# Token-major gates and branch projections in an attention block: 512 weight columns moved in each product

## The diff under test

The gate weights are loaded as halves of 512 rows by 512 columns. Each gate pair is computed with tokens on the partitions: 128 tokens of the input are held and 512 weight columns moved, into two banks (one for each half of the tokens), which stay open over two chunks; ScalarE takes the tanh from the banks, and VectorE's sums are gone. Banks of this stage are placed by a table. The branch projections are turned round in the same way. The sum of the three branches is then token-major, so TensorE transposes it (`merge_turned`, four transposes into one bank), and ScalarE and VectorE split it from that bank. The output projection goes by halves of the tokens, with the four transposes of the sum between, and the split of the first projection weights stands earlier on VectorE.

```diff
+ATT_BANKS = (((0, 1), (2, 3, 4, 5), (6, 7, 0, 2), 3),
+             ((4, 5), (1, 6, 7, 0), (2, 3, 4, 1), 6),
+             ((7, 0), (5, 2, 3, 4), (1, 6, 7, 5), 2))
...
-        bank(f"m{L}", [6, 8, 7, 9, 10, 11])
-        for f in range(4):
-            his.take(f"merged{L}", f)
+        bank(f"m{L}", [6, 8, 7, 9])
+        bank(f"mt{L}", [0], True)
+        bank(f"m{L}", [10, 11])
+        bank(f"mt{L}", range(1, 4), True)
...
-                parts += [(c, [columns(of("w_in"), c * 256)]) for c in range(9, 21)]
+                parts += [(9 + n, [half(of("w_in"), 9 * 256 + n // 2 * 512, n % 2)]) for n in range(12)]
...
                 def gates(ns):
                     for n in ns:
-                        if 3 < n < 10:
-                            two_sums(slots[f"w_in{L}", 9 + n], [banks[f"g{L}", (n, j)] for j in range(2)])
-                        else:
-                            two_tiles(slots[f"w_in{L}", 9 + n], banks[f"g{L}", n])
+                        u, p = slots[f"w_in{L}", 9 + n], n // 2
+                        if n % 2 == 0:
+                            gate_banks[p] = [open_bank(banks[f"g{L}", n + tt]) for tt in range(TT)]
+                        arrived(u)
+                        for tt in range(TT):
+                            half_rows(u, gate_banks[p][tt][0], tt, n % 2, gate_banks[p][tt][1])
+                        freed(u)
...
                     o, end = open_bank(banks[f"m{L}", 4 * b + f])
-                    for j in range(2):
-                        for k in ks:
-                            w, c = tall(slots[f"w_p{L}", k // 2].r), (2 * f + j) * P
-                            product(o[:, j * S:(j + 1) * S], lambda i: w[i][:, k % 2, c:c + P],
-                                    lambda i: yT1[i][:, k, :], k == ks[0], k == ks[-1],
-                                    end if (j, k) == (1, ks[-1]) else None)
+                    for k in ks:
+                        w = tall(slots[f"w_p{L}", k // 2].r)
+                        product(o[:, :], lambda i: yT1[i][:, k, tt * P:(tt + 1) * P],
+                                lambda i: w[i][:, k % 2, h * 512:(h + 1) * 512], k == ks[0], k == ks[-1],
+                                end if k == ks[-1] else None)
+
+                def merge_turned(f):
+
+                    wait(V["merge_added"], L * 4 + (f + 1))
+                    o, end = open_bank(banks[f"mt{L}", f])
+                    for j in range(4):
+                        mm(o[:, j * P:(j + 1) * P], mrg[:, f, j * P:(j + 1) * P], None, inc=end if j == 3 else None,
+                           transpose=True)
...
-                for f in range(1, 4):
-                    merged(2, f)
+                merged(2, 1)
+                merge_turned(0)
+                merged(2, 2)
+                merged(2, 3)
...
-                project(f"w_out{L}", 4, mrgs, lambda c: pe.wait_ge(V["merged"], L * 4 + (c + 1)), turned)
+                us = [slots[f"w_out{L}", c] for c in range(4)]
+
+                def out_rows(c, tt, end=None, between=None):
+                    wait(V["merged"], L * 4 + 2 * (c // 2) + tt + 1)
+                    acc_rows(us[c], lambda i: mrgs[i][:, 2 * c:2 * c + 2, :], tt, c == 0, c == 3, end, between)
+
+                arrived(us[0])
+                out_rows(0, 0)
+                merge_turned(1)
+                arrived(us[1])
+                out_rows(1, 0)
+                merge_turned(2)
+                out_rows(0, 1, slot_free[us[0].r])
+                arrived(us[2])
+                out_rows(2, 0)
+                merge_turned(3)
+                arrived(us[3])
+                out_rows(3, 0, V["acc_full"])
+                out_rows(1, 1, slot_free[us[1].r])
+                out_rows(2, 1, slot_free[us[2].r])
+                out_rows(3, 1, V["acc_full"], ((0, 0), turned))
+                freed(us[3])
...
                 divisors(0)
-                gate_sums(4)
-                gate_sums(5)
                 scores(1)
...
-                gate_sums(8)
                 y_low(1)
-                gate_sums(9)
+                weights.through(slots[f"w_p{L}", 0])
                 scores(3)
...
                 gated(1, 3)
-                lo_merged(0)
                 weights.through(slots[f"w_out{L}", 1])
                 added(1)
+                lo_merged(0)
                 gated_last(2)
+                summed(2)
+                added(3)
+                weights.through(slots[f"w_out{L}", 2])
                 lo_merged(1)
-                summed(2)
-                weights.through(slots[f"w_out{L}", 2])
+                weights.through(slots[f"w_out{L}", 3])
                 lo_merged(2)
-                added(3)
-                weights.through(slots[f"w_out{L}", 3])
                 lo_merged(3)
```

More of the change, by code:

```diff
@@ L136, in use, with take @@
         self.width, self.at = width, at
-    def take(self, *key, weight=1):
-        r = self.at % self.width
-        self.at += 1
+    def take(self, *key, weight=1, r=None):
+        if r is None:
+            r = self.at % self.width
+            self.at += 1
         u = self.named[key] = Use(r, self.uses[r], self.fills[r] + weight, len(self.made))
@@ L186, in plan, with gate, placed @@
             bank(f"qkv{L}", [(c[0], tt) for tt in range(len(c))])
[L188 to L194, removed]
+        def gate(ns, rs=()):
+            slot(f"w_in{L}", [9 + n for n in ns])
+            placed(f"g{L}", [2 * (n // 2) + tt for n in ns if n % 2 == 0 for tt in range(TT)], rs)
+        def placed(name, ns, rs, hi=False):
+            for n, r in zip(ns, rs):
+                banks.take(name, n, r=r)
+                if hi:
+                    his.take(name, n)
+        gate([0, 1], (0, 1))
+        gate([2], (6, 7))
+        placed(f"qk{L}", range(7), (0, 1, 2, 3, 4, 5, 0))
         if L == 0:
-            bank("par", [0])
+            placed("par", [0], (1,))
         gate([3])
[L198 to L207, removed]
+        placed(f"s{L}", range(4), (2, 3, 4, 5))
+        for g, (pair, pt, sc, y) in enumerate(ATT_BANKS):
+            gate([4 + 2 * g, 5 + 2 * g], pair)
+            placed(f"pt{L}", range(4 * g, 4 * g + 4), pt)
+            placed(f"s{L}", range(4 * g + 4, 4 * g + 8), sc)
+            placed(f"y{L}", [g], (y,), True)
+        placed(f"s{L}", range(16, 20), (3, 4, 0, 1))
+        gate([10, 11], (6, 7))
+        placed(f"pt{L}", range(12, 16), (5, 3, 4, 0))
+        placed(f"y{L}", [3, 4], (1, 2))
         banks.use(NSUM, f"att{L}")
@@ L477, in build @@
         bank_read = [sem(f"bank_read{r}") for r in range(NBANK)]
-        names = ("gate_summed rot_summed rot_ready ident_loaded first_loaded first_hi first_lo loaded gain_loaded pos_loaded x_loaded0 x_loaded1 rows_loaded grows_loaded tok_loaded zeroed angles_ready softplus_in softplus_exp lam_in lam_exp "
+        names = ("rot_summed rot_ready ident_loaded first_loaded first_hi first_lo loaded gain_loaded pos_loaded x_loaded0 x_loaded1 rows_loaded grows_loaded tok_loaded zeroed angles_ready softplus_in softplus_exp lam_in lam_exp "
                  "x_squared var_ready std_ready xn_ready qk_squared qk_var qk_std c_scaled roped_ab roped_c "
@@ L1061, in _ @@
                         token_pair([slots[f"w_in{L}", n] for n in c], [banks[f"qkv{L}", (c[0], tt)] for tt in range(TT)])
+                gate_banks = {}
                 def gates(ns):
                     for n in ns:
-                        if 3 < n < 10:
-                            two_sums(slots[f"w_in{L}", 9 + n], [banks[f"g{L}", (n, j)] for j in range(2)])
-                        else:
-                            two_tiles(slots[f"w_in{L}", 9 + n], banks[f"g{L}", n])
+                        u, p = slots[f"w_in{L}", 9 + n], n // 2
[5 more added lines that the diff above has]
+                        freed(u)
                 def window_head(i):
@@ L1151, in merged @@
                     ks = ((0, 1), (2, 3, 4, 5), (6, 7))[b]
+                    h, tt = divmod(f, TT)
                     o, end = open_bank(banks[f"m{L}", 4 * b + f])
-                    for j in range(2):
-                        for k in ks:
-                            w, c = tall(slots[f"w_p{L}", k // 2].r), (2 * f + j) * P
-                            product(o[:, j * S:(j + 1) * S], lambda i: w[i][:, k % 2, c:c + P],
-                                    lambda i: yT1[i][:, k, :], k == ks[0], k == ks[-1],
-                                    end if (j, k) == (1, ks[-1]) else None)
+                    for k in ks:
[9 more added lines that the diff above has]
+                           transpose=True)
                 in_sbuf(f"y{L}", [0])
@@ L1661, in gate @@
                          func=ACT.Tanh, scale=0.5)
-                def gate_out(n):
-                    act.wait_ge(V["gate_summed"], L * 6 + n - 3)
-                    A(gat[:, 2 * n:2 * n + 2, :], gat[:, 2 * n:2 * n + 2, :], ACT.Tanh, scale=0.5)
                 def turned(g):
@@ L1683, in _ @@
                 gate_split(3)
+                gate_split(4)
```

(30 more changed lines are left out.)

## The program it belongs to

```python
h = rms_norm(x, attn_norm[i])
proj = h @ w_in[i]                       # 2304 columns for q, k, v, then 3 * 1024 gate columns
qa, ka, va, qb, kb, vb, qc, kc, vc, gates = jnp.split(proj, SPLIT_POINTS, axis=-1)
ya = moba_attention(...); yb = sliding_window_sink_attention(...); yc = differential_attention(...)
g = jax.nn.sigmoid(gates.reshape(B, S, N_BRANCH, D))
merged = g[:, :, 0] * (ya @ w_pa[i]) + g[:, :, 1] * (yb @ w_pb[i]) + g[:, :, 2] * (yc @ w_pc[i])
x = x + merged @ w_out[i]
```

## The kernel as it stood

| | before |
|---|---|
| median of 3 runs | 2064.87 us (2064.67 to 2065.03) |
| the profiled execution's own time | 2064.94 us |
| its span in the trace | 2063.1 us |
| TensorE (PE) busy | 2047.0 us, 99% of the span, 11,155 matmuls |
| VectorE (DVE) busy | 1540.6 us, 75% |
| ScalarE (ACT) busy | 1053.7 us, 51% |
| GpSimd (POOL) busy | 170.5 us, 8% |
| chain that ended last | PE 94%, DVE 3%, DVEq 1%, ACT 1% |
| granted TensorE clock | 0.9 or more of full speed in all 40 slices |

### Profiler output for the unedited kernel

How to read it: one execution, slowest core, us unless ns; L and a number is a source line. 1 busy time by engine, 2 the same in 40 slices (tenths; PEclk the granted TensorE clock), 3 DMA queues, 4 the chain that set the end, 5 groups by cost and what they waited for, 6 DMA issues and landing times.

```text
span 2063.1 us, 26974 instructions
## 1 busy us (share of the span) xinstructions
PE 2047.0 (99%) x11155; PEld 1756.8 (85%) x11155; DVE 1540.6 (75%) x1704; ACT 1053.7 (51%) x1236; POOL 170.5 (8%) x94
## 2 busy tenths in 40 slices
PE   8999999999999999999999999999999999999998
PEld 7988888898988888778888988888888888788887
DVE  6888899789978767676766797666876667567665
ACT  5574655456556555455433665445644344455432
POOL 3001121020112105000000000000000005000000
PEclk9999999999999999999999999999999999999999
DMA  8544555564455556555655665655366656455653
GB/s 279 174 138 168 183 197 186 182 200 143 143 186 198 189 175 195 178 184 175 213 185 181 191 204 181 207 188 156 131 204 206 197 182 206 143 188 180 214 194 102
DMA packets 244739, 377.67 MB, mean 183 GB/s; under 512 B 14101, under 2 KB 179210, under 8 KB 244618
## 3 DMA queue, kind: packets, MB, share of 16 engines
q1 hardware_dynamic: 244474, 375.42, 55.3%
q10 hardware_dynamic: 144, 0.52, 0.1%
HBM read 374.87 MB, written 1.05 MB: 182 GB/s over the span
## 4 chain that ended last, share of the span: by engine, by line
PE 94%; DVE 3%; DVEq 1%; ACT 1%; DMA 0%; issue 0%; SPq 0%; ACTq 0%
PE bank L738 47%; PE acc L738 44%; PE bank L736 2%; DVE slot_lo L2069 1%; DVEq L2064 1%; ACT slot_hi L1536 1%; PE acc L736 0%; DMA tab<-in_attn_norm 0%; DVE arena L2326 0%; DVEq L2328 0%; DVE arena L2158 0%; ACT split L1553 0%; DVE arena L2445 0%; DVE arena L2398 0%; DVE arena L2484 0%
## 5 line engine op out<-in xcount | busy, mean ns | idle before, releaser
L2069 DVE TENSOR_TENSOR slot_lo<-slot,slot_hi 128x2048 fp32r<-128x2048 f32 (+1 forms) x343 | 789.7, 2309 | 268.4 <-ACT slot_hi L1536 267.4
L1536 ACT ACTIVATE slot_hi<-slot 128x2048 fp32r<-128x2048 f32 (+1 forms) x343 | 650.3, 1904 | 379.0 <-DMA slot<-in_mlp_w 311.3
L738 PE MATMUL acc<-slot_hi,split 128*128 128x512 f32 x2236 | 711.8, 392 | 1.7 <-DVE split L2428 0.8
L738 PE MATMUL bank<-split,slot_hi 128*128 128x512 f32 (+1 forms) x2292 | 536.2, 366 | 0.3 <-ACT arena L1531 0.3
L738 PEld LDWEIGHTS acc<-slot_hi,split 128*128 128x128 f32 x2236 | 420.2, 188 | 90.0 <-issue 1.8
L738 PEld LDWEIGHTS bank<-split,slot_hi 128*128 128x128 f32 x2292 | 403.7, 189 | 62.0 <-issue 1.5
L738 PE MATMUL acc<-slot_lo,split 128*128 128x512 f32 x1118 | 436.0, 390 | 0.0
L738 PE MATMUL bank<-split,slot_lo 128*128 128x256 f32 x2022 | 320.7, 282 | 0.0
L738 PEld LDWEIGHTS bank<-split,slot_lo 128*128 128x128 f32 x2022 | 290.8, 191 | 17.1
L738 PEld LDWEIGHTS acc<-slot_lo,split 128*128 128x128 f32 x1118 | 210.3, 188 | 40.8 <-issue 1.0
L738 PE MATMUL bank<-slot_hi,split 128*128 128x512 f32 (+1 forms) x804 | 219.0, 381 | 0.4 <-ACT split L1553 0.3
(11 more groups left out here) (249 smaller groups left out, 1541.0 us busy)
## 6 DMA issues: line engine op xcount, KB each, us to landing
slot<-in_mlp_w SPq DMA_DIRECT2D x128, 1024.0 KB, 5.4
slot<-in_ret_w_in SPq DMA_DIRECT2D x48, 1024.0 KB, 5.2
slot<-in_w_up SPq DMA_DIRECT2D x40, 1024.0 KB, 5.1
slot<-in_w_in SPq DMA_DIRECT2D x37, 1024.0 KB, 5.3
slot<-in_w_down SPq DMA_DIRECT2D x22, 1024.0 KB, 4.9
slot<-in_ret_w_o SPq DMA_DIRECT2D x16, 1024.0 KB, 4.9
slot<-in_lru_w_in SPq DMA_DIRECT2D x10, 1024.0 KB, 5.2
slot<-in_w_out SPq DMA_DIRECT2D x8, 1024.0 KB, 4.9
```

Of the source, the lines that this page charges most:

```text
L738: i = nc.tensor.matmul(o, w, m, start=start, stop=stop)
L1536: A(whi[u.r][:, 0:u.cols], raw[u.r][:, 0:u.cols], ACT.Copy).then_inc(slot_hi[u.r], 1)
L2069: TTO(wlo[u.r][:, 0:u.cols], raw[u.r][:, 0:u.cols], f32(whi[u.r][:, 0:u.cols]), ALU.subtract)\
```

## Forecast, written ahead of the run

TensorE, 99% busy, was taken as the bound. Per layer, 2.0 us saved less 1.6 of merge wait left 0.4, about 0.8 with the earlier split: 1.6 us in all, giving 2063.3 us, range 2059.8 to 2066.2.

## Measured

The edit cost 0.96% of the run time.

| | before | after |
|---|---|---|
| median of 5 runs | 2064.76 us (2064.67 to 2065.03) | 2084.53 us (2082.16 to 2087.61) |
| ratio | 1 | 1.0096 (95% interval 1.0085 to 1.0107) |
| the profiled execution's own time | 2064.94 us | 2087.61 us |
| its span | 2063.1 us | 2085.8 us |
| PE busy, matmuls | 2047.0 us, 11,155 | 2051.9 us, 10,611 |

The kernel became 19.8 us slower, where 1.6 us faster was forecast. The profiled execution of after is the slowest of its five: it took 22.7 us longer than the profiled one of before, so the waits read from it are those of a slow execution.

What follows compares the result with a forecast made beforehand.

Steps and rivals of the forecast that it cites:

- That nets to 2.0 us off each layer: Gates, branch projections and transposes: the products' savings less the added transposes take 2.0 us off each layer.
- the end of the merge: Merge: TensorE waits longer for the first low half, 1.5 to 3 us a layer, 2.0 likeliest, less 0.4 falling away.
- hold up the softmax: Softmax: banks placed by hand delay it; with a merge wait of 4 us this gives about 2068 us.
- the slower case: Whole kernel: softmax held up and merge wait grown to 4 us, about 2068 us; slower by over 0.2%, chance 0.07.
- 2.6 us a layer off the gates: Gate chunks: twelve chunks of 24 wide products cost 65.3 us per layer, so about 2.6 us go.
- 1.2 off the branch projections: Branch projections: 192 narrow products become 96 wide ones, 23.0 to 21.8 us per layer.
- 1.8 for the transposes: Merged sum: four groups of four transposes, about 0.45 us each with the switch, add 1.8 us per layer.
- The 0.4 us a layer: VectorE: splitting the first projection weights earlier wins time, raising the net saving from 0.4 to about 0.8 us per layer.
- A later wait: After the merge: later waits have time to spare because the output projection is spread by token halves; no loss counted.

## Looking back

### Why the prediction was wrong

**The main cause: a bank that was not yet empty.** TensorE writes each sum into a bank, and the kernel lets it start a new sum there only after another engine has copied out the old one. The first pair of gate chunks was placed by hand into banks 0 and 1. Bank 1 still held the last q/k/v pair, which ScalarE copies out only after the head statistics. TensorE stood for 6.8 us in one layer and 5.3 in the other, and then ran at half clock (granted 0.50, that is 1.2 GHz) for some 6 us each time, losing about 2.9 us more. With the pair moved to banks 3 and 4 and nothing else changed, the kernel took 2068.7 us in place of 2084.5. That is 15.8 of the 19.8 us by which the change was slower.

**The step that failed.** The prediction worked out the gates' saving and let it arrive in full: "That nets to 2.0 us off each layer". It then looked for a new wait only at the end of the merge, and named the hand-placed banks merely as something that might "hold up the softmax", in the slower case. Who holds banks 0 and 1 when the first gate opens them was not followed back, so a wait at the start of the gates was put at nothing; it measured 6.8 and 5.3 us, and about 2.9 us of half clock behind each. It could have been read beforehand: in the profile of before, ScalarE starts to copy the last q/k/v pair at 68.6 us, over 5 us after TensorE starts on the gates at 63.1:

```profile
63.14 0.40 PE L738 MATMUL bank<-split,slot_hi 128*128 128x256 f32 x2
68.58 1.19 ACT L1655 ACTIVATE arena<-bank 128x256 f32<-128x256 f32 x4
```

The ring had handed the gates bank 3, and the copy was harmless.

**The arithmetic of the products was right.** Forecast were 2.6 us a layer off the gates, 1.2 off the branch projections, and 1.8 for the transposes. Read in the second layer of a kernel that has the change, but with the first gate pair in free banks and one VectorE split put later: a pair of gate chunks that had been two-bank sums took 11.02 us against 11.30; all gate stages together, with the q/k/v products ahead of them, came out 2.7 us shorter, of which 0.25 is a wait between softmax steps that fell away. The stage from the first branch projection to the next norm's first turning was 1.03 us longer, of which 0.45 is more waiting for the low halves; so the transposes cost more than the projections save by 0.6 us, as forecast (1.8 - 1.2). The 0.4 us a layer that the prediction added for the earlier split of the first projection weights had no row behind it, and no run tested it.

**The wait at the merge was over-estimated.** The output projection cannot start before VectorE has the low half of the first part of the merged sum, and VectorE has a weight split, a gated product and an addition to do ahead of it. A wait of 1.5 to 3 us a layer was forecast there, 2.0 likeliest; 0.9 was measured, against 0.4 before. The order was as forecast, and the term that was mis-sized is the split: it took 2.28 us, not the 3.38 of the trace before. This time GpSimd's addition beside it was the one that took longer (3.28 us against 1.67).

**A later wait was said to have time to spare, and had none.** The prediction held that spreading the output projection by token halves left slack. But the first output-weight chunk is now freed only after its second token half; the up-projection chunk that takes its slot lands at 201.0 us, and VectorE splits it ahead of the addition that begins the next norm. TensorE waited 2.0 us for the normalised rows in each layer, and in the profiled execution it again ran at half clock behind each of these waits. With the split moved behind the first half of that norm, on top of the free banks, the kernel took 2065.2 us, 3.5 us less.

**Why even the mended kernel is no faster than before** (ratio 1.0002, interval 0.9993 to 1.0012). Free banks and the later split together undo the loss, to within the noise, yet only 0.2 us of the gain is left in the second layer: from the last turning ahead of its q/k/v products to the turning back of the up-projection it took 197.8 us against 198.1. The arithmetic and the softmax wait that fell away save about 2.1 us there together (2.7 - 0.6); 0.45 goes to the longer wait at the merge, 0.85 to a wait for the second half of the normalised rows, and about 0.5 into the two turnings of the normalised rows, whose eight transposes take 1.27 and 1.32 us against 1.03; that they catch up with VectorE's rows fits this, but was not tested. VectorE ends both waits. In the first layer the same stretch became longer, 203.4 us against 202.3: the 0.45 and 0.85 us are lost there too, and TensorE, which came to the turning of q and k earlier than before, had to wait 0.8 us for VectorE, whose rows were ready 0.6 us later than before; why they were later was not tested.

**The clock.** Behind the gaps of 6.8 and 5.3 us the granted clock was 0.50, that is 1.2 GHz, and after some 6 us of products it was back at 1.00, that is 2.4 GHz. With TensorE kept busy by products that nobody reads, through the same waits, the clock stayed whole and the kernel took 2080.5 us in place of 2084.5. The Trainium skill, "TensorE: Matmul & The Clock Gate", Part 1 (The HAM clock gate), says that an idle TensorE falls to 1.2 GHz and sustained work brings back 2.4. The trace agrees on the two levels and on the order.

### What to carry to other kernels

When buffers that went round in a ring are placed by hand, list for each new place who wrote it last and when its reader finishes by the trace, not only who uses it next; here the costliest place was the first one, at the seam to the stage that still goes by the ring. A wait that the profile gives to "issue" may be a bank whose reader is late: look for the copy that ends at that moment on the other engines. On a kernel whose main engine is 99% busy, a saving of 2 us a layer is used up by one new wait of that length.

### What the runs showed of the hardware

A wait cost more than its length. The gaps of 6.8 and 5.3 us were each followed by about 6.1 us at half clock, some 2.9 us more. After shorter waits the outcome was not the same each time: behind a wait of 2.0 us in the profile of the change the granted clock was 0.51 for 3.5 us (in the other layer, behind the same wait, 0.61 over 4.4 us), while behind waits of 2.6 and 2.0 us in the profile of the kernel with the first gate pair in free banks it stayed at 1.00. The five runs of the change lay 5.5 us apart and those of the kernel before 0.4; that this spread comes from the clock fits their mean granted clocks (0.994 and 0.995 in the three slower ones, 0.997 in the two faster). So do the ten runs with the first gate pair in free banks: the five with a mean clock of 0.998 took 2068.7 to 2070.8 us, the five with 0.999 took 2067.1 to 2068.7. It was not tested by itself.
